# An eight-core decoder layer: two more weight panels multiplied in plain fp32 at the end, and a reordered step list

## The chip, the cores and the metric

One Trainium2 chip, all 8 cores. Each core computes 64 of the 512 output rows; nothing is exchanged between cores. The time is device microseconds of the slowest core, median over the runs. Names used: PE is TensorE, ACT is ScalarE, DVE is VectorE, POOL is GpSimd, SP is the engine that issues the weight loads.

## The reference

```python
def hybrid_layer(x, mem, ...):
    xn = rmsnorm(x, g_mix)
    proj = xn @ w_in                  # -> b,c,h | q,k,v | qi,ki,wi | qm | gates
    y_a = (b_a * causal_dwconv(c_a * h_a, conv_a_w)) @ w_a_out
    y_b = dsa_attention(rmsnorm(q), rmsnorm(k), v, qi, ki, wi) @ w_b_out   # top-128 keys by the indexer
    y_m = cross_attention(qm, memn @ w_mem_kv) @ w_m_out
    merged = gates[0] * y_a + gates[1] * y_b + gates[2] * y_m
    x = x + merged @ w_o
    up = causal_dwconv(rmsnorm(x, g_ffn) @ w_up, conv_f_w)   # 1024 -> 2 * 2816
    gate, val = jnp.split(up, 2, axis=-1)
    return x + (jax.nn.silu(gate) * val) @ w_down            # 2816 -> 1024
```

D_MODEL 1024, SEQ 512, BATCH 1, DEPTH 1, 256 memory tokens, everything fp32.

## The kernel before, in words

The weights are cut into 76 panels of 128 partitions x 2048 numbers (1 MB; some are smaller). SP loads them in order into ten buffers `raw0` to `raw9`; `place` (line 242 on) says which. A load waits until the panel that had its buffer is used up (`load_panel`, L549 on). Panels are numbered in the order of use: 0 and 1 are k, 2 and 3 qi, 4 and 5 q, 6 and 7 v, 8 and 9 qm, 10 and 11 gy, 12 to 15 km and vm, 16 to 31 c, h, b and the gates, 32 to 37 the output projections wa, wy, wm (twice), 38 to 41 wo. From 42 on it is the feed-forward part: 11 pairs j of panels, gate ("up", 2j) and value ("up", 2j+1), and 12 panels ("down", d); down panel d follows pair d+4.

A panel is used in one of two ways. **Split:** ACT copies it to an fp32r tile `whi` (L839), DVE writes the rest `wlo = raw - whi` (L1040), both in two pieces, and PE makes three fp32r matmuls of each product: hi x hi, lo x hi, hi x lo. There are four `whi`/`wlo` tiles, and ACT may write one only when PE is done with its panel of four splits before. **Whole** (function `whole`): PE multiplies the raw fp32 panel, with no work on ACT or DVE; each such matmul appears in the trace as two records. Whole before the change are the gate panels of all pairs, c and the first two gy panels.

In pair j > 0 `up_pair` weaves the two: `gate_tile` (L1233) has 128x128 of the gate panel as stationary side and 66 columns of `x2_t` as moving side, so its result is already feature-major; the value panel is the moving side of three split matmuls (L1247, L1251, L1252), its result is row-major and goes through ACT (`u_tok`, L743) and two PE transposes ("up back", L1205). Then DVE scales and convolves ("up back": L1136, L1140, L1145, L1154), ACT makes silu, DVE `hidden` (L1162), ACT and DVE split `hidden` into high and low (L875, L1167), and a down panel is four times two matmuls of 512 columns (L1482, L1483), whose stationary side is 64 high and 64 low columns of `hidden` side by side. At the end the two halves are added (L880, L1173, L1175) and stored (L611).

What sets the order is `plan()`: it writes one list of steps, and each engine walks through the whole list and does its own part of each step, in order. `product` is a PE step; `later(n, step)` puts a step behind the n-th product from there; `chain` does that for the normalisation ("chain norm", DVE L1053) and the transpose ("turn") of a k, q, qm or km block; ("split", p) is ACT's and ("split low", p) DVE's half of a split, and both stand three panels ahead of their use:

```python
        if p + N_SPLIT - 1 < len(panels) and not whole(panels[p + N_SPLIT - 1]):
            add(("split", p + N_SPLIT - 1), ("split low", p + N_SPLIT - 1))
```

Parts of the first stage that the change touches: "causal" is four DVE instructions on `far`, `score`, `work` (L1062 to L1065); "ki" makes `k_stack` (DVE rl L911, ACT L716, DVE L913); the turns of qi are read into `q_stack` by ACT (L765) and DVE (L943); PE's turns use two banks in alternation, so a turn waits until the turn two before it is read. "mg" is the transpose of half of `merged`, which wo multiplies (ACT mT_hi L781, DVE mT_lo L953).

## Time and profile before

| what | value |
|---|---|
| runs of the kernel | 324.68, 323.03, 327.32 us (median 324.68) |
| the profiled execution's own time | 322.43 us |
| its span, slowest core (core 5) | 320.6 us |
| spans of the cores | 317.2 to 320.6 us |
| busy on core 5 | PE 297.9 us (93%), DVE 263.1 (82%), ACT 193.0 (60%), POOL 28.6 (9%) |
| loaded | 84.70 MB, 265 GB/s over the span |
| mean granted clock of the cores | 0.979 to 0.991 |

The difference of 1.8 us between time and span lies around the first and the last instruction. Times in views are microseconds from the span's start. A wait in brackets behind a row is the idle time before the row's first instruction, and who ended it.

### The profile page before, as it was taken

The numbers are of one execution on the slowest core, as the hardware profiler recorded it, in microseconds if no ns is written. First come the engines' busy times: TensorE is split into PE (matmuls) and PEld (weight loads), VectorE is DVE, ScalarE is ACT, GpSimd is POOL, SyncE is SP. The second block draws the span as 40 slices with busy tenths as digits, with TensorE's granted clock in tenths as the row PEclk, the third lists the DMA queues.
The fourth block names the chain that finished last, engine by engine and source line by source line (L and its number), as shares of the span: only waits on it lengthen the run. The fifth ranks groups of instructions, "written<-read, shape, count | busy, mean of one in ns | idle before, by whom it ended". The sixth has DMA issues, their size and how long they took to land.

```text
span 320.6 us, 5386 instructions; the slowest of 8 cores (317.2 to 320.6 us)
## 1 busy us (share of the span) xinstructions
PE 297.9 (93%) x2030; PEld 235.0 (73%) x2030; DVE 263.1 (82%) x475; ACT 193.0 (60%) x322; POOL 28.6 (9%) x38
## 2 busy tenths in 40 slices
PE   8699799799999989999999999889999999999944
PEld 8699775699848985455566756546999899999822
DVE  1574886986599999898997779995577999999983
ACT  3667867972385147476589787552645566666621
POOL 2004481060010110000000000000000000000001
PEclk9999799999999999999999999999999999999997
DMA  6999999770249914999698999999989999999401
GB/s 107 326 329 322 342 299 312 296 264 0 60 155 314 311 81 112 312 329 324 245 358 289 307 323 315 336 338 355 328 300 352 323 327 331 345 333 346 160 0 34
DMA packets 13273, 85.30 MB, mean 266 GB/s; under 512 B 1532, under 2 KB 1660, under 8 KB 3904
## 3 DMA queue, kind: packets, MB, share of 16 engines
q1 hardware_dynamic: 12760, 83.83, 79.0%
q0 software_dynamic: 272, 1.05, 1.0%
q8 instruction: 16, 0.26, 0.3%
q10 hardware_dynamic: 216, 0.09, 0.1%
q14 instruction: 9, 0.07, 0.1%
HBM read 84.70 MB, written 0.26 MB: 265 GB/s over the span
## 4 chain that ended last, share of the span: by engine, by line
DVE 40%; PE 37%; DMA 10%; ACT 6%; issue 5%; SPq 1%; POOL 0%; ACTq 0%; DVEq 0%
DVE wlo L1040 21%; PE bank L1181 9%; PE bank L1182 8%; PE bank L1183 8%; DMA x_feat<-x_features 5%; DMA raw<-panel 4%; DVE taps L1145 3%; ACT whi L839 3%; DVE conv L1154 3%; PE bank L1423 3%; PE bank L1226 2%; PE bank L1205 2%; DVE work L1082 2%; PE bank L1444 2%; DVE taps L1140 1%
## 5 line engine op out<-in xcount | busy, mean ns | idle before, releaser
L1040 DVE TENSOR_TENSOR wlo<-raw,whi 128x1024 fp32r<-128x1024 f32 (+2 forms) x119 | 136.6, 1190 | 16.2 <-ACT whi L839 15.7
L839 ACT ACTIVATE whi<-raw 128x1024 fp32r<-128x1024 f32 (+2 forms) x120 | 116.4, 1022 | 8.2 <-DMA raw<-panel 4.7
L1233 PE MATMUL bank<-x_t,raw 128*128 128x66 f32 x352 | 54.2, 251 | 0.9 <-DVE x_t L967 0.6
L1233 PEld LDWEIGHTS bank<-x_t,raw 128*128 128x128 f32 x352 | 51.5, 190 | 1.2 <-DVE x_t L967 0.7
L1181 PE MATMUL bank<-whi,xn_hi 128*128 128x256 f32 x128 | 37.1, 290 | 2.8 <-DVE wlo L1031 1.5
L1182 PE MATMUL bank<-whi,xn_lo 128*128 128x256 f32 x128 | 36.7, 287 | 0.0
L1183 PE MATMUL bank<-wlo,xn_hi 128*128 128x256 f32 x128 | 36.6, 286 | 0.0
L1181 PE MATMUL bank<-whi,xo_hi 128*68 128x512 f32 (+2 forms) x96 | 35.0, 369 | 0.0
L1182 PE MATMUL bank<-whi,xo_lo 128*68 128x512 f32 (+2 forms) x96 | 33.9, 357 | 0.0
L1183 PE MATMUL bank<-wlo,xo_hi 128*68 128x512 f32 (+2 forms) x96 | 33.9, 356 | 0.0
L1181 PEld LDWEIGHTS bank<-whi,xn_hi 128*128 128x128 f32 x128 | 24.8, 194 | 3.5 <-DVE wlo L1031 1.7
L1182 PEld LDWEIGHTS bank<-whi,xn_lo 128*128 128x128 f32 x128 | 24.9, 195 | 0.2
L1247 PE MATMUL bank<-whi,xo_hi 128*66 128x256 f32 x80 | 25.0, 312 | 0.0
L1251 PE MATMUL bank<-whi,xo_lo 128*66 128x256 f32 x80 | 25.0, 312 | 0.0
L1183 PEld LDWEIGHTS bank<-wlo,xn_hi 128*128 128x128 f32 x128 | 24.9, 194 | 0.0
L1252 PE MATMUL bank<-wlo,xo_hi 128*66 128x256 f32 x80 | 22.6, 282 | 0.0
L661 POOL TENSOR_TENSOR c_stats<-c_stats,m_half 128x8 f32<-128x8 f32 (+3 forms) x8 | 16.4, 2051 | 57.3 <-DVE c_stats L905 57.3
L1181 PEld LDWEIGHTS bank<-whi,xo_hi 128*68 128x68 f32 (+1 forms) x96 | 13.2, 138 | 10.3 <-issue 3.2
L824 ACT ACTIVATE silu<-conv 128x128 f32<-128x128 f32 x11 | 3.4, 311 | 28.5 <-DVE conv L1154 28.5
L1181 PE MATMUL bank<-whi,memn_hi 128*128 128x256 f32 x64 | 18.6, 291 | 0.0
L1183 PEld LDWEIGHTS bank<-wlo,xo_hi 128*68 128x68 f32 (+1 forms) x96 | 13.2, 138 | 6.7
L1182 PE MATMUL bank<-whi,memn_lo 128*128 128x256 f32 x64 | 18.0, 281 | 0.0
(212 smaller groups left out, 565.6 us busy)
## 6 DMA issues: line engine op xcount, KB each, us to landing
raw<-panel SPq DMA_DIRECT2D x71, 1024.0 KB, 11.0
raw<-panel SPq DMA_DIRECT2D x4, 512.0 KB, 11.8
x_tok<-x SPq DMA_DIRECT2D x4, 512.0 KB, 18.7
raw<-panel SPq DMA_DIRECT2D x2, 592.0 KB, 22.0
x_feat<-x_features SPq DMA_DIRECT2D x1, 1024.0 KB, 17.6
mem_feat<-mem_features SPq DMA_DIRECT2D x1, 1024.0 KB, 19.3
mem_tok<-mem POOLq DMA_DIRECT2D x1, 1024.0 KB, 13.3
x_feat<-x_features SPq DMA_DIRECT2D x2, 256.0 KB, 5.9
```

Source lines behind the costliest of these rows:

```text
L661: pool.tensor_tensor(st[:, 16:16 + n], st[:, 8:8 + n], m_half[0:rows, 0:n], ALU.pow).then_inc(c_pow, 1)
L839: act.activation(whi[split_at[p] % N_SPLIT][:, sl], raw[place[p]][:, sl], ACT.Copy)\
L1040: dve.tensor_tensor(wlo[at][:, sl], raw[place[p]][:, sl], whi[at][:, sl], ALU.subtract)\
L1145: dve.scalar_tensor_tensor(taps[:, at], up_t[:, i * UPR + 1:i * UPR + 1 + OWN], col(tap_f(1, (i // 2) * FT + 2 * j + i % 2)), taps[:, at], ...
L1154: dve.scalar_tensor_tensor(conv[:, j % 2, at], up_t[:, i * UPR + 2:i * UPR + 2 + OWN], col(tap_f(2, (i // 2) * FT + 2 * j + i % 2)), taps[ ...
L1181: pe.matmul(o, a[0], b[0], start=start, stop=False)
L1182: pe.matmul(o, a[1], b[0], start=False, stop=False)
L1183: return pe.matmul(o, a[0], b[1], start=False, stop=stop)
L1233: return pe.matmul(ps[:, c * UPR:(c + 1) * UPR], w[:, k, c * P:(c + 1) * P], x2_t[:, k, :], start=start, stop=stop)
L1247: pe.matmul(tb[0:UPR, 0:COLS], x2_hi[:, k, :], w[0][:, k, :], start=k == 0, stop=False)
L1251: pe.matmul(tb[0:UPR, 0:COLS], x2_lo[:, k, :], w[0][:, k, :], start=False, stop=False)
L1252: last = pe.matmul(tb[0:UPR, 0:COLS], x2_hi[:, k, :], w[1][:, k, :], start=False, stop=k == KD - 1)
```

## The change

At the end of the list: the value panel of the last pair ("up", 21) and the down panel of the pair before it, ("down", 9), become whole. The last pair then makes 16 gate and 16 value tiles in one bank, has no `u_tok` and no transposes; down panel 9 is multiplied by plain `hidden` as a 64-column stationary side, and `hidden` of pair 9 is not split. The splits of panels 74 and 75 stand together behind product down 6, and silu, hidden and the split of `hidden` of pair 10 get places of their own.

In the first part: norm, features and split steps of the k stage are spread otherwise, and the factors and the gained rows are made in one step "scales"; the position row is added to `far` early ("positions"), "causal" keeps two of its four instructions (the mask, and one that adds it to `far`) and stands ahead of product ki; splits 7, 8 and 9 move from ahead of q and v to behind the first three products of v; the chain norm of km comes one product earlier; for wa, wy and wm the DVE half of the split three panels ahead comes behind the product and its readers; the turn of the second half of merged comes one product earlier; SP loads the core's own rows ahead of panel 3.

```diff
+LAST_PAIR = FT // 2 - 1
 def whole(panel):
-    return panel[0] == "up" and panel[1] % 2 == 0 or panel in (("gy", 0), ("gy", 1), ("c", 0), ("c", 1))
+    return panel[0] == "up" and (panel[1] % 2 == 0 or panel[1] == FT - 1) or panel == ("down", FT // 2 - 2) or panel in (("gy", 0), ("gy", 1), ("c", 0), ("c", 1))
...
     def chain(key):
-        later(2, ("chain norm", key))
+        later(1 if key[0] == "km" else 2, ("chain norm", key))
...
                     if (b, half) == (1, 0):
-                        add(("norm", 0), ("norm", 1))
+                        add(("positions",), ("norm", 0), ("norm", 1))
                     if (b, half) == (2, 0):
-                        add(("norm", 2), ("norm", 3), ("split", 2), ("split low", 2))
+                        add(("norm", 2))
                     if (b, half) == (2, 1):
-                        add(("features", 4), ("norm", TB))
+                        add(("norm", 3), ("split", 2), ("split low", 2))
                     if (b, half) == (TB - 1, 0):
-                        add(("split", 3), ("split low", 3))
+                        add(("features", 4), ("norm", TB), ("split", 3), ("split low", 3))
                     if (b, half) == (TB - 1, 1):
-                        add(("split", N_SPLIT), ("split low", N_SPLIT))
+                        add(("scales",), ("split", N_SPLIT), ("split low", N_SPLIT))
...
-        if p + N_SPLIT - 1 < len(panels) and not whole(panels[p + N_SPLIT - 1]):
-            add(("split", p + N_SPLIT - 1), ("split low", p + N_SPLIT - 1))
+        ahead = p + N_SPLIT - 1
+        late = panels[p:ahead] in (panels[4:7], panels[5:8], panels[6:9])
+        late = late or ahead > len(panels) - 3
+        low_behind = kind in ("wa", "wy", "wm")
+        if ahead < len(panels) and not whole(panels[ahead]) and not late:
+            add(("split", ahead), *[("split low", ahead)] * (not low_behind))
...
+                if (kind, i) == ("v", 0) and t < 3:
+                    add(("split", p + 1 + t), ("split low", p + 1 + t))
...
+                add(("causal",))
                 product("product", ("ki",), 0)
                 later(1, ("turn", ("qi", 0)), ("turn", ("qi", 1)))
-                add(("causal",))
...
             if kind == "wm":
-                later(1 + i, ("turn", ("mg", i)))
+                later(1, ("turn", ("mg", i)))
+            if not whole(panels[ahead]):
+                add(("split low", ahead))
...
                 if j < FT // 2 - 1:
                     later(3, ("hidden", j))
+                if j < FT // 2 - 2:
                     later(4, ("hidden high", j), ("hidden low", j))
-                else:
-                    later(1, ("silu", j))
-                    later(2, ("hidden", j), ("hidden high", j), ("hidden low", j))
         else:
             product("down", i)
+            last = FT // 2 - 1, len(panels) - 2
+            if panels[p - 1] == ("up", 2 * last[0] + 1):
+                add(("split", last[1]), ("split", last[1] + 1), ("silu", last[0]), ("split low", last[1]))
+            if panels[p - 2] == ("up", 2 * last[0] + 1):
+                add(("hidden", last[0]), ("hidden high", last[0]), ("split low", last[1] + 1), ("hidden low", last[0]))
...
-            load_panel(3)
             load_tokens(TB)
+            load_panel(3)
...
                     link(dve.tensor_scalar(score[:, :], far[:, :], 0.0, MASKED, ALU.is_lt, ALU.mult))
-                    link(dve.tensor_scalar(work[:, :], far[:, :], 0.0, FAR, ALU.is_lt, ALU.mult))
-                    link(dve.tensor_tensor(far[:, :], far[:, :], work[:, :], ALU.add))
+                    link(dve.scalar_tensor_tensor(far[:, :], score[:, :], FAR / MASKED, far[:, :], ALU.mult, ALU.add))
...
                     j = key[1]
+                    if j == LAST_PAIR:
+                        p = panel_at["up", 2 * j + part]
+                        pe.wait_ge(raw_landed[place[p]], 16 * filled[p])
+                        for c in range(2):
+                            for k in range(KD):
+                                last = gate_tile(ps, j, c, k, (part, c, k) == (0, 0, 0), (part, c, k) == (1, 1, KD - 1), part)
+                        last.then_inc(panel_used if part == 0 else bank_ready, 1)
+                        return
...
+                    if whole(panels[p]):
+                        pe.wait_ge(hid_done, pair + 1)
+                        pe.wait_ge(raw_landed[place[p]], 16 * filled[p])
+                        for c in range(n_k):
+                            for half in range(2):
+                                last = pe.matmul(s_bank[half][0:OWN, :], hidden[:, pair % 2, c * OWN:(c + 1) * OWN],
+                                                 whole_panel(p)[:, c, half * 512:half * 512 + 512], start=False, stop=False)
+                        last.then_inc(panel_used, 1)
+                        continue
```

## Rows read from the trace of the kernel before

**Rows 1.** The page, part 2: busy tenths in 40 slices of 8.0 us.

```profile
PE   8699799799999989999999999889999999999944
DVE  1574886986599999898997779995577999999983
DMA  6999999770249914999698999999989999999401
```

**Rows 2.** Waits of PE, whole span: total us, times, longest us.

```profile
PE bank L1205 <- DVE qn L1053: 3.0, 2, 1.9
PE bank L1205 <- DVE q_stack L943: 1.8, 1, 1.8
PE bank L1181 <- DVEq L957: 1.5, 1, 1.5
PE bank L1205 <- DVE merged L930: 0.9, 1, 0.9
```

**Rows 3.** Timeline of PE, last pair and the down panels behind it.

```profile
294.01 0.39 PE L1233 MATMUL bank<-x_t,raw 128*128 128x66 f32 x2
...
299.65 0.40 PE L1482 MATMUL bank<-whi,hl_b 128*128 128x512 f32 x1
...
301.51 0.28 PE L1205 MATMUL bank<-ident,u_tok 66*128 66x66 f32 x2
...
306.71 0.50 PE L1482 MATMUL bank<-whi,hl_b 128*128 128x512 f32 x1 [1.12 <-DVE hl_b L1167]
...
312.27 0.80 PE L1482 MATMUL bank<-whi,hl_b 128*128 128x512 f32 x1 [3.42 <-DVE hl_b L1167]
```

**Rows 4.** Timeline of DVE, last 21 us.

```profile
299.37 4.62 DVE L1040 TENSOR_TENSOR wlo<-raw,whi 128x1024 fp32r<-128x1024 f32 x4
...
306.58 0.42 DVE L1136 TENSOR_TENSOR up_t<-bank,row_r 128x264 f32<-128x264 f32 x1
...
308.29 0.87 DVE L1154 SCALAR_TENSOR_TENSOR conv<-up_t,cst,taps 128x64 f32<-128x64 f32 x4
...
315.24 0.68 DVE L1173 TENSOR_TENSOR x<-x,bank 64x512 f32<-64x512 f32 x1 [2.10 <-PE bank L1483]
```

**Rows 5.** Timeline of PE, first half of gate panel 42, which has nothing woven in.

```profile
221.52 1.89 PE L1233 MATMUL bank<-x_t,raw 128*128 128x66 f32 x16
223.25 0.41 PE L1205 MATMUL bank<-ident,x 68*128 68x68 f32 x4
```

**Rows 6.** Timeline of PE, two whole panels of 512-column matmuls (gy).

```profile
90.84 7.03 PE L1226 MATMUL bank<-raw,xo 128*68 128x512 f32 x16
```

**Rows 7.** Timeline of ACT, 48 to 57 us.

```profile
48.20 2.01 ACT L839 ACTIVATE whi<-raw 128x1024 fp32r<-128x1024 f32 x2 [3.04 <-DMA raw<-panel]
...
54.19 0.69 ACT L753 ACTIVATE kT<-bank,cst 128x512 f32<-128x512 f32 x1
```

**Rows 8.** Timeline of DVE, 55 to 60 us.

```profile
55.43 0.42 DVE L1063 TENSOR_SCALAR score<-far 68x512 f32<-68x512 f32 x1
...
56.35 0.69 DVE L1065 TENSOR_TENSOR far<-far,work 68x512 f32<-68x512 f32 x1
```

**Rows 9.** Timeline of PE at the second turn of qi.

```profile
54.93 0.41 PE L1205 MATMUL bank<-ident,qi_tok 68*32 68x68 f32 x4 [0.34 <-ACT kT L753]
```

**Rows 10.** Windows: length, busy us of PE, PEld, DVE, ACT, POOL; granted clock; DMA; GB/s.

```profile
30.00:40.00 10.00, 8.14 (x56) 7.93 (x56) 7.81 (x21) 9.17 (x24) 5.95 (x7) 0.83 1.02 333
...
60.00:61.00 1.00, 1.00 (x8) 0.95 (x9) 0.97 (x2) 1.00 (x3) 0.00 (x0) 1.00 0.78 152
...
313.00:314.00 1.00, 1.00 (x4) 0.81 (x3) 0.14 (x1) 0.00 (x0) 0.99 (x1) 0.50 0.00 0
```

**Rows 11.** Timelines of DVE and of PE around the first product of wa.

```profile
192.16 2.36 DVE L1040 TENSOR_TENSOR wlo<-raw,whi 128x1024 fp32r<-128x1024 f32 x2 [0.91 <-ACT whi L839]
...
193.06 0.39 PE L1181 MATMUL bank<-whi,yb_hi 128*68 128x512 f32 x1
```

**Rows 12.** The page, part 5: weight loads of the 128x66 tiles, busy us, mean ns of one.

```profile
L1233 PEld LDWEIGHTS bank<-x_t,raw 128*128 128x128 f32 x352 | 51.5, 190 | 1.2 <-DVE x_t L967 0.7
```

More of the change, by code:

```diff
@@ L279, in completes @@
             return {("wo", key[1]): True, ("wo", 2 + key[1]): key}
-        if kind == "up":
+        if kind == "up" and key[1] < LAST_PAIR:
             return {("up", pair): True, ("up", pair + 1): ("rows turned", key)}
@@ L294, in hybrid_layer @@
             turns.append(s[1])
-        elif s[0] == "product" and s[1][0] == "up" and s[2] == 1:
+        elif s[0] == "product" and s[1][0] == "up" and s[1][1] < LAST_PAIR and s[2] == 1:
             turns.append(s[1])
@@ L641, in _ @@
                         .then_inc(n_rstd, 1)
-                elif step == ("copy factors",):
+                elif step == ("load memory",):
                     pool.wait_ge(n_sum, TB)
@@ L1057, in _ @@
                     after_turn(step[1])
-                elif kind == "causal":
+                elif kind == "positions":
                     dve.wait_ge(pool_const, 8)
@@ L1165, in _ @@
                     j = step[1]
-                    dve.wait_ge(h_hi, j + 1)
+                    dve.wait_ge(h_hi, parts_upto(j))
                     dve.tensor_tensor(hl(2 * j)[:, :, OWN:2 * OWN],
@@ L1228, in own_rows_whole, with gate_tile @@
                 return last
-            def gate_tile(ps, j, c, k, start, stop):
-                w = whole_panel(panel_at["up", 2 * j])
-                return pe.matmul(ps[:, c * UPR:(c + 1) * UPR], w[:, k, c * P:(c + 1) * P], x2_t[:, k, :], start=start,
+            def gate_tile(ps, j, c, k, start, stop, side=0):
+                w = whole_panel(panel_at["up", 2 * j + side])
+                return pe.matmul(ps[:, (2 * side + c) * UPR:(2 * side + c + 1) * UPR], w[:, k, c * P:(c + 1) * P], x2_t[:, k, :], start=start,
                                  stop=stop)
@@ L1446, in _ @@
                     last.then_inc(o_ready, 1)
-                elif kind == "up back":
+                elif kind == "up back" and step[1] < LAST_PAIR:
                     j = step[1]
```

24 lines of the change are left out of this document (13 added, 11 removed).

## The prediction

> **What bounds the kernel now.** I read the page's slices first, then the waits of PE, then the timelines around each wait. The slices [rows 1] show PE at 9 tenths in most of them, with dips to 6 to 8 in the front and 4 in the last two, and DVE close behind from slice 11 on. The waits of PE name what is left: 4.5 us in two waits at the end of the feed-forward part [rows 3], and in the first two thirds five waits on DVE of 0.9 to 1.9 us [rows 2] (the "qn" row holds two, 1.9 and 1.1). So the body of the kernel costs what PE costs, and time can be won in two kinds of places: the tail, and the gaps in front. The weight stream [rows 1] is over in slice 38 of 40, some 20 us ahead of the end, so the tail does not wait for loads.
>
> **The tail, where it stands now.** The last pair's product starts at 294.01, and the down panels follow from 299.65 [rows 3]. Eight matmuls of a down panel take 301.51 - 299.65 = 1.86 us. PE then runs out of operands: 1.12 us before 306.71 and 3.42 us before 312.27, both for `hl_b`. Behind the second wait it works at a granted clock of 0.50, its 1.2 GHz level [rows 10]. DVE is why: four pieces of split low (panels 71 and 72) from 299.37 for 4.62 us, two more for panel 73, and only at 306.58 the convolution of the last pair, whose input was ready at about 301.8 [rows 3, 4]. The final additions start at 315.24 [rows 4].
>
> **The tail after the change.** Off DVE go split low 69 and 73, 4.62 / 2 = 2.31 us each, and the high/low split of pair 9; off ACT two copies of a panel (2.01 us each [rows 7]) and `u_tok`. On PE it costs:
> - The last pair: 32 tiles of 128x66, two records each, 64 records. Nothing is woven in, so the nearest row is the half panel that stands alone [rows 5]: 16 records between 221.52 and 223.25, 0.108 us each; by the printed duration, 1.89 us, 0.118. I take 0.11, near the first, which is how the tiles really follow each other: 64 x 0.11 = 7.1 us (6.9 to 7.6), against 299.65 - 294.01 = 5.64 before [rows 3].
> - Down panel 9: 4 plain matmuls, 8 records. By the plain panels of gy it is 7.03 / 16 = 0.44 us each [rows 6], so 3.5 us, against 1.86. A stationary side of 64 instead of 68 columns should change nothing; I allow 3.3 to 3.8.
>
> PE in a row, if nobody makes it wait: 294.0 + 7.1 = 301.1; down 6, 7, 8 three times 1.86, 306.7; down 9 to 310.2; down 10 another 0.93; two of the four matmuls of down 11, 0.47, and the first half of the output is complete at 311.6. Before, it was at 315.24. That is -3.6 us (-2.8 to -4.0). The rest of the tail (additions, store) is DVE's and the queue's and moves along.
>
> Does DVE keep up? Taking no credit for split low 69: up back 9 ends at 299.4, split low 71 and 72 at 304.0, hidden 9 (0.3) 304.3. Its reader, down 9, starts at 306.7. Up back 10 takes 309.16 - 306.58 = 2.6 us [rows 4], to 306.9, then silu in parallel with split low 74 (two half pieces, 1.3 us), hidden, high, half a split low, low: 309.5. Down 10 wants it at 310.2. The cover is 0.7 us here, and 3 us if the removed split low 69 is credited. If it went, PE would wait by the difference, and hardly at half clock. ACT may write `whi` of panel 75 only when down 6 is done (303), ahead of silu 10, which wants 306: covered too. PE now waits for raw 69 and 73 itself; the loads end in slice 38, before 304 [rows 1], 73 is wanted at 306.7.
>
> **The front.** Part by part.
>
> *k and qi.* With norm 3, split 2 and features 4 one product later, the chain norms of k stand in DVE's list ahead of features 4, and the 1.9 us wait before the first turn of k goes; so does the half-clock stretch right behind it (30 to 40 us: granted 0.83, so 3.4 us at 0.50, 1.7 us of work [rows 10]). PE arrives some 3.5 us earlier. But it meets something that does not move: ACT stands 3.04 us for the load of panel 6, until 48.20, and then does, in order, split 6, qi_tok, k_stack and the read of turn k01 at 54.19 [rows 7], and PE's second turn of qi waits for that read, now by 0.34 us [rows 9]. The step list has split 6 in the same place, and the stream is at full share up to there [rows 1]; the order of the core's rows and panel 3 changes no byte ahead of it. So the 3.5 us turn into a longer wait there. Worse, causal (0.42 and, by the row of the addition that it replaces, 0.69 us [rows 8]; 1.15 with the gap) now sits between the chain norm and rl in DVE's list, where it is on this path; before, it ran behind k_stack. PE goes on at 54.9 + 1.15 = 56.1 instead of 54.93. What is won comes behind: ACT and DVE no longer do split 7 ahead of `q_stack`, so the 1.8 us wait [rows 2] goes. Product q:1 is twelve 512-column matmuls of 0.233, 2.8 us, and with the turn it ends at 59.1 instead of the 59.95 at which PE went on before: -0.9 us. Bounds: all of 1.8 us won if causal slips into a DVE gap; 0 if ACT is late too.
>
> Now the clock. PE's wait ahead of 56.1 is about 4.5 us (0.34 + 3.5 + 1.15 = 5.0, less some 0.5 that it waits earlier for features 4). Of the waits seen, one of 1.9 us was followed by half clock, one of 1.8 us was not (60 to 61 us: 1.00 [rows 10]), and the 3.42 us wait was [rows 3, 10]. 4.5 is longer than all of these; I take the half-clock stretch, as long as the one of before: +1.7 us. Together +0.8 (-0.9 without it).
>
> The Trainium skill bears on this: "TensorE: Matmul & The Clock Gate", section "Why this matters for your kernels", wants no longer idle gaps between bursts of matmuls, since the clock falls back to its lower level. By that rule alone the time is the forecast; by the 1.8 us wait alone [rows 2, 10] it is the first rival. The 3.42 us wait sides with the rule, and no run shows 4.5 us.
>
> *Splits 7 to 9* move into product v, where nothing is gained; DVE and the loads have slack at 64 to 96 us (slices 9 to 12: DMA 7, 0, 2, 4 tenths [rows 1]). The loads of panels 11 to 13, which wait for those raw buffers, start later, into those empty slices. 0, with 0 to +0.5.
>
> *km.* The chain norm comes one top-k round (1.5 us) and one reduction earlier, its factor is there, and the second "qn" wait, 1.1 us [rows 2], goes: -1.1. Behind it PE is the bound up to 190, so it stays won.
>
> *wa, wy, wm.* DVE is the bound here. Before, it starts split low 35 at 192.16; now the reader of product wa comes first, and that ends on PE at 193.06 [rows 11]. The same work follows up to `mT_lo`, 0.9 us later, and split low 40 and 41 both stand ahead of `mT_lo` of the second half. The turns come earlier and wait less (0.9 [rows 2]), but wo's second half waits for that `mT_lo` (L957, 1.5 [rows 2]), which comes 0.9 later: +0.9 (0 to +1.5).
>
> **Sum:** against the profiled execution's own 322.43 us: -3.6 + 0.8 - 1.1 + 0.9 = -3.0, 319.4 us. That execution lies 2.2 us under the median of the three runs, 324.68; taken from the median, **321.7 us**.
>
> **Rivals.**
> 1. *PE keeps its full clock after the wait at 56.* Then -3.6 - 0.9 - 1.1 + 0.9 = -4.7: 320.0. For it: the 1.8 us wait; against it: the 3.42 one. Chance 0.22.
> 2. *The front closes all its gaps.* The load of panel 6 is no pin, because ACT's place in the list matters more than I think, and the mg waits go as well: 1.9 + 1.7 + 1.8 + 1.1 + 0.9 + 1.5 = 8.9, and the tail's 3.6: 312.2; half of that front, 316.6. For it: each wait is named in the list; against: the load at 48.20 [rows 7]. Chance 0.12.
> 3. *More half-clock stretches.* At 210 to 217 PE now has two waits of about 1.5 us; were the clock to fall behind both, +3.4: 325.1. Against it: the 1.8 us wait that left the clock whole [rows 2, 10]. Chance 0.10.
> 4. *Slower: weight loads in series.* In the last pair nothing lies between the 128-column fp32 loads. The price per record decides: from 0.16 us the gain of the tail is gone, and at 0.30, the printed load of 0.19 [rows 12] and the 0.11 one after the other, 64 records take 19 us, 12 more: 334. Against it: the same loads fit in 0.108 a record [rows 5]. Chance 0.04, most of it near 330.
> The forecast has 0.47; 0.05 is left for the tail not gaining (324 to 325).
>
> **Numbers.** Range 317.5 to 325.0: it leaves out the better part of rival 2 and rival 4. A measurement of this kernel can tell about 2% from no change, 6.5 us. Faster by more (under 318.2) is most of rival 2: 0.13. Slower by more (over 331.2): 0.03. Within 2%: 0.84.
>
> **What would show it.** Right: 64 records of L1233 at the end in about 7.1 us; down 9 in 3.5; no PE wait over 1 us between the last pair and the end, granted clock 1.0 there; the final additions 3.6 us sooner after the last pair's start. A wait of 4 to 5 us before the second turn of qi, with 0.50 behind it; no waits on `q_stack` and at km; the L957 wait as long as before or longer. Wrong: panel 6 split before 48 us, or PE past the second turn of qi before 55; a `hl_b` wait left; 0.16 us or more per record.

## The result, and the profile after

The changed kernel takes 321.09 us in the median (20 runs) against 324.29 us for the kernel before on the same chip (20 runs); the ratio is 0.9916, 95% interval 0.9892 to 0.994. Forecast: 321.7 us, less than the 2% that count as faster. The ratio alone, taken of 324.29, is -2.7 us, with an interval of -1.9 to -3.5. So the total came out near the forecast, though not all of its steps were right. (In some executions a die runs at a lower clock throughout; they are in no ratio here, and where few others are left the table below lists the times of those others in place of a median.)

The cores view, after: the fastest core, and the slowest, core 2, from which the views are where no other core is named.

```profile
core 1: 315.1 us, clock 0.989
core 2: 318.9 us, clock 0.992
```

The waits of PE, after (total us, times, longest us). They answer to [rows 2]: `qn` and `q_stack` are gone, the turn of qi has taken their place, and of the two waits of the merge stage one is longer (1.7, was 0.9) and the other as good as unchanged (1.7, was 1.5). No `hl_b` wait of the tail is left. The wait for `wlo` (L1055) stands at 18.17 us, among the first products of k; before, the same wait was 1.4 us on core 5. Over the cores it is 0.6 to 1.8 us before and 0.65 to 3.2 after; the prediction doesn't name it, and no run tries it by itself.

```profile
PE bank L1221 <- ACT kT L769: 3.9, 1, 3.9
PE bank L1197 <- DVE wlo L1055: 2.9, 1, 2.9
PE bank L1221 <- DVE merged L946: 1.7, 1, 1.7
PE bank L1197 <- DVEq L973: 1.7, 1, 1.7
```

Timeline of PE around the second turn of qi, after; it answers to [rows 9].

```profile
52.73 0.40 PE L1221 MATMUL bank<-ident,qi_tok 68*32 68x68 f32 x4
57.00 0.41 PE L1221 MATMUL bank<-ident,qi_tok 68*32 68x68 f32 x4 [3.87 <-ACT kT L769]
...
57.73 0.63 PE L1199 MATMUL bank<-wlo,xo_hi 128*68 128x512 f32 x1
58.16 0.63 PE L1197 MATMUL bank<-whi,xo_hi 128*68 128x512 f32 x1
...
61.13 0.39 PE L1198 MATMUL bank<-whi,xo_lo 128*68 128x512 f32 x1
...
61.94 0.48 PE L1435 MATMUL bank<-k_stack,q_stack 96*68 96x512 f32 x1
```

PE stands 3.87 us, and from 57.73 to 61.13 the matmuls of one product follow each other at 0.43 us and not at 0.23: 3.4 us at half clock. The windows show the same as a granted clock (the number ahead of the DMA share): 0.88 and 0.95 are 1.2 and 0.5 us of full clock lost.

```profile
50.00:60.00 10.00, 6.13 (x30) 3.60 (x28) 6.20 (x9) 5.46 (x12) 0.00 (x0) 0.88 0.99 328
60.00:70.00 10.00, 10.00 (x73) 8.92 (x72) 5.33 (x8) 6.13 (x11) 1.85 (x2) 0.95 0.07 31
```

What PE waits for there is a chain through the panel's load, DVE and ACT. First the timeline of ACT, after, which answers to [rows 7]:

```profile
49.10 2.01 ACT L855 ACTIVATE whi<-raw 128x1024 fp32r<-128x1024 f32 x2 [2.29 <-DMA raw<-panel]
...
54.95 1.28 ACT L732 ACTIVATE k_stack<-rl 32x512 fp32r<-32x512 f32 x2 [2.86 <-DVE rl L927]
56.26 0.69 ACT L769 ACTIVATE kT<-bank,cst 128x512 f32<-128x512 f32 x1
```

Then that of DVE, after, which answers to [rows 8]. The two steps of `causal` (L1080, L1081) stand between the key's norm and `rl`; `rl` comes 1.17 us after the norm's end would allow.

```profile
52.47 0.68 DVE L1068 TENSOR_TENSOR qn<-bank,c_stats 128x512 f32<-128x512 f32 x1
53.07 0.41 DVE L1080 TENSOR_SCALAR score<-far 68x512 f32<-68x512 f32 x1
53.52 0.69 DVE L1081 SCALAR_TENSOR_TENSOR far<-score,far 68x512 f32<-68x512 f32 x1
54.24 0.68 DVE L927 TENSOR_TENSOR rl<-bank,rl 32x512 f32<-32x512 f32 x1
```

The tail on PE, after; it answers to [rows 3]. No row has a wait.

```profile
295.35 7.31 PE L1249 MATMUL bank<-x_t,raw 128*128 128x66 f32 x64
...
308.26 3.65 PE L1502 MATMUL bank<-raw,hidden 128*64 128x512 f32 x8
311.83 0.50 PE L1517 MATMUL bank<-whi,hl_b 128*128 128x512 f32 x1
```

The tail on DVE, after, which answers to [rows 4]. The convolution's input is taken at 304.69 behind one group of split low; before, at 306.58.

```profile
299.94 4.62 DVE L1055 TENSOR_TENSOR wlo<-raw,whi 128x1024 fp32r<-128x1024 f32 x4
304.49 0.28 DVE L1178 TENSOR_TENSOR hidden<-silu,conv 128x128 f32<-128x128 f32 x1
304.69 0.42 DVE L1152 TENSOR_TENSOR up_t<-bank,row_r 128x264 f32<-128x264 f32 x1
...
310.23 0.28 DVE L1183 TENSOR_TENSOR hl_b<-hidden,hl_b 128x128 fp32r<-128x128 f32 x1
313.54 0.68 DVE L1189 TENSOR_TENSOR x<-x,bank 64x512 f32<-64x512 f32 x1 [3.03 <-PE bank L1518]
```

**The ledger.** It divides the span at the start, the first indexer product (61.94 above), the first matmul of wa, the first tile of up, the last pair (its transposes, which begin 0.12 us ahead of the L1249 row), all on PE, and the final additions on DVE. All times in us, one profiled execution each; "slowest" is core 5 before and core 2 after.

| stage | forecast | slowest core | mean of 8 cores |
|---|---|---|---|
| to the first indexer product | +0.8 | 60.36 to 61.94: +1.58 | 59.27 to 59.23: 0.0 |
| to wa (km is in here) | -1.1 | 129.93 to 128.59: -1.34 | 129.92 to 128.63: -1.3 |
| wa to up (the merge) | +0.9 | 31.23 to 32.34: +1.11 | 31.24 to 32.33: +1.1 |
| up to the last pair | 0 | 72.37 to 72.36: 0 | 72.53 to 72.80: +0.3 |
| the tail | -3.6 | 21.35 to 18.31: -3.04 | 20.72 to 18.31: -2.4 |
| sum | -3.0 | -1.7 | -2.4 |

The medians say -3.2. The second and third stage are the same on all cores to 0.1 us, so their rows can be trusted. The +0.3 of the fourth is clock: cores 4, 5 and 7 have 3.4 us at half clock from 223 to 225 us on, behind a wait of 0.59 us for `x_t`, and need 73.5 us where the other five need 72.4; before, core 3 alone had it. Windows of core 4, after:

```profile
220.00:230.00 10.00, 9.07 (x69) 8.81 (x68) 4.12 (x10) 4.46 (x9) 0.55 (x1) 0.83 1.01 341
```

The first stage differs between the cores of one execution by up to 4.5 us (57.5 to 61.9 after, 58.0 to 60.5 before), and one profiled execution says little about it. Six profiled executions of kernels with the changed front as it is (this one, front_only, down_only, value_only, mg_first and low_front below) have a mean over the cores of 58.1 to 59.9 us, two with the old front (before, tail_only) 59.3 and 59.7. So the front's first stage is worth nothing that this spread of 1.8 us lets one see.

### The profile page after: what moved, and what is told of

Its sections match the earlier page's. It is cut to its first block, busy times and chain, and to the rows that moved or that the text cites. A ratio compares the mean times of both kernels' runs of the same rounds, so it can differ in the third digit from the quotient of the medians.

```text
span 318.9 us, 5381 instructions; the slowest of 8 cores (315.1 to 318.9 us)
## 1 busy us (share of the span) xinstructions
PE 299.3 (94%) x2036; PEld 234.8 (74%) x2036; DVE 258.7 (81%) x469; ACT 188.8 (59%) x316; POOL 25.3 (8%) x38
## 4 chain that ended last, share of the span: by engine, by line
PE 63%; DVE 17%; DMA 9%; ACT 6%; issue 2%; SPq 1%; POOL 0%; ACTq 0%; DVEq 0%
PE bank L1197 11%; PE bank L1199 11%; PE bank L1198 11%; DVE wlo L1055 10%; PE bank L1249 7%; DMA x_feat<-x_features 5%; PE bank L1242 4%; DMA raw<-panel 4%; PE bank L1517 3%; PE bank L1518 3%; PE bank L1448 3%; PE bank L1221 2%; ACT whi L855 2%; PE bank L1469 2%; PE bank L1268 2%
## 5 line engine op out<-in xcount | busy, mean ns | idle before, releaser
L1055 DVE TENSOR_TENSOR wlo<-raw,whi 128x1024 fp32r<-128x1024 f32 (+2 forms) x115 | 131.8, 1189 | 16.5 <-ACT whi L855 16.1
L855 ACT ACTIVATE whi<-raw 128x1024 fp32r<-128x1024 f32 (+2 forms) x116 | 112.6, 1022 | 12.5 <-DMA raw<-panel 7.6
L1249 PE MATMUL bank<-x_t,raw 128*128 128x66 f32 x384 | 56.5, 256 | 0.9 <-DVE x_t L983 0.6
L1249 PEld LDWEIGHTS bank<-x_t,raw 128*128 128x128 f32 x384 | 54.0, 190 | 1.3 <-DVE x_t L983 0.7
L1198 PEld LDWEIGHTS bank<-whi,xn_lo 128*128 128x128 f32 x128 | 24.1, 189 | 0.2
L1199 PEld LDWEIGHTS bank<-wlo,xn_hi 128*128 128x128 f32 x128 | 24.1, 188 | 0.0
L1267 PE MATMUL bank<-whi,xo_lo 128*66 128x256 f32 x72 | 22.5, 312 | 0.0
L1263 PE MATMUL bank<-whi,xo_hi 128*66 128x256 f32 x72 | 22.5, 312 | 0.0
L1268 PE MATMUL bank<-wlo,xo_hi 128*66 128x256 f32 x72 | 20.3, 282 | 0.0
L1199 PE MATMUL bank<-wlo,memn_hi 128*128 128x256 f32 x64 | 18.0, 281 | 0.0
```

Source lines behind the costliest of these rows:

```text
L855: act.activation(whi[split_at[p] % N_SPLIT][:, sl], raw[place[p]][:, sl], ACT.Copy)\
L1055: dve.tensor_tensor(wlo[at][:, sl], raw[place[p]][:, sl], whi[at][:, sl], ALU.subtract)\
L1198: pe.matmul(o, a[1], b[0], start=False, stop=False)
L1199: return pe.matmul(o, a[0], b[1], start=False, stop=stop)
L1249: return pe.matmul(ps[:, (2 * side + c) * UPR:(2 * side + c + 1) * UPR], w[:, k, c * P:(c + 1) * P], x2_t[:, k, :], start=start, stop=stop)
L1263: pe.matmul(tb[0:UPR, 0:COLS], x2_hi[:, k, :], w[0][:, k, :], start=k == 0, stop=False)
```

## The experiments

Twelve kernels, in three groups that shared a chip each. Every edit is on the changed kernel, lines as the diff ahead of the prediction has them. Ratios are to the kernel before, runs in turn on the same chip, with the 95% interval. Per-stage times are those of the ledger, over the 8 cores of the profiled execution; the second turn of qi is taken at its own first record, on cores without a wait too. No interval here reaches a gain of 2% but that of three_busy and, with few times, those of k_back and three_edits.

| kernel | median us | ratio |
|---|---|---|
| tail_only | 322.11 | 0.9922 (0.9883 to 0.9962) |
| front_only | 323.45 | 0.9968 (0.9933 to 1.0002) |
| busy_gap | 320.42 | 0.9860 (0.9817 to 0.9903) |
| causal_back | 320.40 | 0.9849 (0.9803 to 0.9896) |
| down_only | 320.40 | 0.9874 (0.9837 to 0.9910) |
| value_only | 322.41 | 0.9940 (0.9910 to 0.9970) |
| mg_first | 320.57 | 0.9881 (0.9836 to 0.9927) |
| low_front | 321.46 | 0.9923 (0.9890 to 0.9956) |
| k_back | 320.33, 322.71 | 0.9914 (0.9769 to 1.0059) |
| splits_back | 322.31 | 0.9937 (0.9881 to 0.9993) |
| three_edits | 318.85, 321.73 | 0.9876 (0.9720 to 1.0032) |
| three_busy | 317.64, 318.00, 319.70 | 0.9819 (0.9724 to 0.9914) |

A row that lists its times rests on two or three of them, against three of the kernel before; its interval is wide accordingly.

**tail_only and front_only: the two halves alone.** tail_only takes every edit of the front back; front_only takes the tail's back.

```
 # front_only
-LAST_PAIR = FT // 2 - 1
+LAST_PAIR = FT // 2
...
-    return panel[0] == "up" and (panel[1] % 2 == 0 or panel[1] == FT - 1) or panel == ("down", FT // 2 - 2) or ...
+    return panel[0] == "up" and panel[1] % 2 == 0 or ...
...
```

> The two whole panels and the tail order of the change, with the first part and the wa/wy/wm stage as before. Theory (tail -3, front a small loss): from the start of the last pair to the final additions 18.2 us, as in the changed kernel, against 21.2 before; the waits of before in the front (qn 1.9 and 1.1, q_stack 1.8, merged 0.9, L957 1.5) are all there again, and the time is 3.0 to 3.6 us under before, ratio 0.989 to 0.991, so not slower than the whole change (0.9916). Rival (the reordered front carries the gain): ratio 0.995 or more.

> The reordered first part and wa/wy/wm stage, with the panels and the tail of before. Theory: second turn of qi at about 57 us, half-clock stretch behind it, no q_stack wait, merged wait 1.7 and mT_lo wait 1.7; last pair starts 0.5 to 1.5 us later than before, the tail takes 21.2 us; ratio 1.001 to 1.004. Rival (the front gains): ratio 0.996 or less.

Measured: the tail alone gives 0.9922, the front alone 0.9968; the whole change has 0.9916. Tail_only has the tail at 18.31 us on every core, as the whole change has. Front_only has km's -1.3 and the merge's +1.1, and 20.8 to 21.4 in the tail. So what can be shown to be won is the tail's, and the front, the longer part of the diff, is worth nothing that this measurement can tell: its interval ends at 1.0002. Both expectations were missed by a little: the tail gives -2.5 us (-1.2 to -3.8) and not -3.0 to -3.6, and the front, expected at a loss (1.001 to 1.004), has -1.0 us (0 to -2.2). Of km's -1.3 one can say that it is km's: that stage takes 128.6 us in every kernel with the change of km, also where the splits (splits_back), the k part (k_back) or causal (causal_back) are taken back, and 129.9 in the two without it.

**down_only and value_only: which panel makes the tail.**

```
 # down_only
-LAST_PAIR = FT // 2 - 1
+LAST_PAIR = FT // 2
...
-    return panel[0] == "up" and (panel[1] % 2 == 0 or panel[1] == FT - 1) or panel == ("down", FT // 2 - 2) or ...
+    return panel[0] == "up" and panel[1] % 2 == 0 or panel == ("down", FT // 2 - 2) or ...
...
-        late = late or ahead > len(panels) - 3
...
 # value_only
-    return panel[0] == "up" and (panel[1] % 2 == 0 or panel[1] == FT - 1) or panel == ("down", FT // 2 - 2) or ...
+    return panel[0] == "up" and (panel[1] % 2 == 0 or panel[1] == FT - 1) or ...
...
```

In down_only the last splits, silu and the split of `hidden` have their old places again too; value_only keeps the new ones. So "the value panel" below means the panel together with this order of steps; no run parts the two.

> The changed kernel with the last value panel split and woven in again (transposes, u_tok and the old order of the last splits are back); down panel 9 stays whole. Its tail by rows of before and after: last pair 5.6 us instead of 7.1; DVE has split low 69 back, but not 73, so the last split of hidden is ready about 15.9 us after the last pair's start, PE is there after 15 us. Theory: from the last pair's start to the final additions 17.6 to 18.2 us, no longer than the 18.2 of the whole change, since DVE's relief by the value panel was not wanted; time equal to the changed kernel's within 0.6 us, ratio 0.989 to 0.993. Rival (both panels are needed): 19 us or more, ratio 0.994 or more.

> The changed kernel with down panel 9 split again (and hidden of pair 9 in high and low); the last value panel stays whole. Theory: split low 73 stands in front of the last convolution, the last hl_b comes about 2.5 us later than in the changed kernel, and PE, which is 1.7 us sooner through down 9, waits 2.5 to 3.5 us for it, perhaps at half clock afterwards: 19.0 to 20.3 us from the last pair's start to the additions against 18.2; ratio 0.994 to 0.998. Rival (the value panel alone carries the gain): 18.2 us or less, no hl_b wait.

Measured, us from the last pair to the additions, mean of the cores: neither panel plain 21.22 (front_only), the value panel alone 20.10, the down panel alone 17.68, both 18.31. By these the plain down panel is worth 3.5 us by itself, and the plain value panel 1.1 us without it. The kernel before, whose tail has the same steps as that of front_only, has 20.72, so both figures may be 0.5 us less. With the down panel plain, the value panel costs 0.63 us: there each kernel has the same time on all eight cores to 0.04 us. The rows show why. With the down panel alone, PE in down_only (core 3) waits twice for a short time, at full clock:

```profile
306.98 3.65 PE L1499 MATMUL bank<-raw,hidden 128*64 128x512 f32 x8
311.28 0.50 PE L1514 MATMUL bank<-whi,hl_b 128*128 128x512 f32 x1 [0.66 <-DVE hl_b L1180]
...
313.36 0.50 PE L1514 MATMUL bank<-whi,hl_b 128*128 128x512 f32 x1 [0.36 <-POOL wlo L667]
```

That is 1.0 us of waits, which the plain value panel takes away for 1.5 to 1.6 us more of PE in the last pair. With the value panel alone (value_only, core 0) the last pair takes its 7.3 us, and PE then stands still for 2.72 us; in the list the low split of the down panel again stands ahead of the operand that it waits for:

```profile
294.39 7.31 PE L1249 MATMUL bank<-x_t,raw 128*128 128x66 f32 x64
...
311.95 0.50 PE L1517 MATMUL bank<-whi,hl_b 128*128 128x512 f32 x1 [2.72 <-DVE hl_b L1183]
```

So of the two panels in the title the value panel is one that the tail would have been 0.63 us better without. The totals say the same by their middle, 0.9874 against 0.9916, but their intervals overlap.

**causal_back: the mask's two steps behind the turns of qi again.**

```
-                add(("causal",))
                 product("product", ("ki",), 0)
                 later(1, ("turn", ("qi", 0)), ("turn", ("qi", 1)))
+                add(("causal",))
```

> The changed kernel, with the two causal instructions behind product ki again (DVE then runs them behind k_stack). Theory: k_stack, the read of turn k01 and PE's second turn of qi come 1.1 to 1.2 us earlier, the wait there is shorter by as much, q_stack is still ready in time; 0.8 to 1.2 us under the changed kernel, ratio 0.988 to 0.989 (more if the shorter wait leaves the clock whole). Rival (DVE's 1.1 us is not on that path, or comes back as a wait for q_stack): second turn of qi within 0.3 us of the changed kernel's, or a q_stack wait of about 1 us, ratio 0.9916.

Measured: 0.9849, 320.40 us. DVE in causal_back (core 2) goes from the key's norm to `rl` in 0.6 us, where the changed kernel needs 1.77 (52.47 to 54.24 above):

```profile
51.03 0.68 DVE L1068 TENSOR_TENSOR qn<-bank,c_stats 128x512 f32<-128x512 f32 x1
51.63 0.67 DVE L927 TENSOR_TENSOR rl<-bank,rl 32x512 f32<-32x512 f32 x1
```

So the 1.15 us that the prediction charged for causal's place are there. The second turn of qi comes at 51.6 to 55.4 after a wait of 0 to 3.3 us (after: 53.4 to 57.0 after 0 to 4.5), and the first indexer product at 57.12 in the mean, where the whole change has 59.23. Six cores have 3.4 us from the one to the other, two 4.9; in the change it is three and five. The 57.12 lie 1.0 us below the lowest of the six executions with the changed front (58.1 to 59.9), but three_edits below, with the same place of causal, has 58.53: what the stage wins beyond the 1.15 us is not told apart from its spread. The interval of the ratio, 0.9803 to 0.9896, only touches that of the change, 0.9892 to 0.994: probably faster than the change, by about 2 us; the two were not run side by side.

**busy_gap: ten plain 128x128 matmuls on the constant tile, which nobody reads, ahead of the second turn of qi.**

```
+                    if step[1] == ("qi", 1):
+                        keep_busy(10)
                     do_turn(step[1])
```

> The changed kernel, with 10 matmuls of identity by identity (about 3 us, result unused) on PE ahead of the second turn of qi, where it waits 2 to 4 us. Theory (the wait costs the clock): granted clock 1.00 between 50 and 70 us instead of 3.4 us at 0.50, product q:1 in 2.8 us instead of 4.4, and the time 1.0 to 1.7 us under the changed kernel's: ratio to before 0.986 to 0.989. Rival (the clock there is given back later, or falls anyway): ratio 0.9916 or above, and 0.50 is still seen between 55 and 65 us.

Measured: 0.9860, 320.42 us. PE in busy_gap (core 2): 20 records fill 2.3 us of the gap, and everything behind it follows at 0.23 us.

```profile
52.05 0.40 PE L1221 MATMUL bank<-ident,qi_tok 68*32 68x68 f32 x4
52.29 2.45 PE L1204 MATMUL bank<-ident 128*128 128x128 f32 x20
54.57 0.40 PE L1221 MATMUL bank<-ident,qi_tok 68*32 68x68 f32 x4
...
57.95 0.48 PE L1437 MATMUL bank<-k_stack,q_stack 96*68 96x512 f32 x1
```

From the turn to the indexer product 3.38 us on seven cores. The eighth, core 5, has 2.17 us of wait left behind its ten matmuls and 4.9 us; core 6 has the same 2.17 us and keeps its clock. The clock's step of the prediction is confirmed by this: take most of the idle time away and leave all else, and the 0.43 us matmuls go. The stage as a whole was not seen to gain: the first indexer product stands at 59.12 us in the mean (after: 59.23), as the second turn of qi comes at 55.55 (after: 54.84). So the ratio, which is as expected and whose interval overlaps that of the change, is not accounted for by the profiled execution.

**k_back and splits_back: the rest of the front in two parts.** k_back puts norm 3, split 2, features 4 and the scales back into their old places, and token block 4 behind panel 3; causal has all its four instructions again, but stays ahead of ki. Splits_back puts the splits of panels 7 to 9 back ahead of the two products of q and the first of v.

```
 # k_back
-                        add(("positions",), ("norm", 0), ("norm", 1))
+                        add(("norm", 0), ("norm", 1))
...
-                        add(("norm", 2))
+                        add(("norm", 2), ("norm", 3), ("split", 2), ("split low", 2))
...
-                        add(("norm", 3), ("split", 2), ("split low", 2))
+                        add(("features", 4), ("norm", TB), ("own rows",))
...
 # splits_back
-        late = panels[p:ahead] in (panels[4:7], panels[5:8], panels[6:9])
-        late = late or ahead > len(panels) - 3
+        late = ahead > len(panels) - 3
...
-                if (kind, i) == ("v", 0) and t < 3:
-                    add(("split", p + 1 + t), ("split low", p + 1 + t))
```

> The k part of the list and the offsets' and scales' places go back to the kernel before (norm 3, split 2, features 4, the positions inside causal, token block 4 behind panel 3); splits 7 to 9, causal ahead of ki, km, mg and the tail stay as in the changed kernel. Theory (the place before the second turn of qi is pinned by panel 6's load and by causal): the 1.9 us wait before the first turn of k and the half clock behind it come back, PE reaches the second turn of qi some 3.5 us later and waits there by about 1.5 us (0.2 to 0.8 as before, plus 1.15 to 1.5 for causal), with full clock behind it on most cores, so 3.4 to 3.6 us from that turn to the first indexer product; that turn itself starts within 0.5 us of the changed kernel's, and the whole is the same or up to 1.2 us faster: 319.5 to 321.3. Rival (the k part really gains its 3.5 us): the second turn of qi starts 2 us or more later, and the time is 322.5 to 324.

> The splits of panels 7 to 9 go back to their places ahead of ki and q, out of product v. My step said that with them the wait for q_stack went: expected is that it comes back, 1.0 to 1.8 us ahead of the first indexer product, on the cores with full clock behind the turn of qi, so 5.0 to 5.5 us from the second turn of qi to the first indexer product on all cores and none at 3.4; on the cores with half clock the extra time hides part of it. Time 321.5 to 322.5. Rival (causal's move away from behind k_stack is what frees q_stack): 3.4 to 3.6 us stay on some cores and the time is 321.

Measured for k_back: the second turn of qi comes at 55.04 in the mean, against 54.84 with the whole change, so reaching it earlier had won nothing: the place is pinned. The wait there falls from 2.5 to 0.6 us in the mean, none of the eight cores has half clock behind it (3.38 us to the indexer product on each), and that product comes 0.8 us sooner in the mean, 58.42, which is within the spread of that stage. The ratio, 0.9914 with an interval of 0.977 to 1.006, tells nothing against the change. One part of what I expected was wrong in kind: the wait at the first turn of k, which the prediction took from the profiled core, is not on every core. In k_back cores 2 and 5 have it (2.95 and 2.67 us), with half clock behind it, cores 6 and 7 have 1.0 us with full clock, and cores 0, 1, 3 and 4 have 0.4 us of it or none. PE of core 2, and then the windows of cores 2 and 1:

```profile
35.84 1.11 PE L1221 MATMUL bank<-ident,qn 128*128 128x128 f32 x4 [2.95 <-DVE qn L1069]
```

```profile
30.00:40.00 10.00, 7.05 (x50) 6.86 (x49) 7.52 (x22) 9.80 (x24) 6.77 (x7) 0.83 1.02 332
...
30.00:40.00 10.00, 10.00 (x92) 10.00 (x91) 8.47 (x23) 10.00 (x23) 5.99 (x8) 1.00 1.01 357
```

It was so before the change too: only cores 1 and 5, the two slowest, had the 0.83 of [rows 10], and cores 0, 3, 4 and 7 had no such wait.

Measured for splits_back: 0.9937. From the turn to the indexer product 3.79 to 4.22 us on the four cores with full clock, 4.88 to 6.04 on the others, and none at 3.4. So the splits do hold up `q_stack`, but by 0.4 to 0.8 us (3.79 and 4.22 less 3.38), not the 1.0 to 1.8 expected; before the change the same distance was 4.95 to 5.43. PE's wait there, at its longest (core 5), and then the timeline of ACT (core 1), with the split between kT and q_stack:

```profile
58.87 0.66 PE L1218 MATMUL bank<-ident,qn 128*128 128x128 f32 x4 [0.61 <-DVE q_stack L956]
```

```profile
53.77 0.69 ACT L766 ACTIVATE kT<-bank,cst 128x512 f32<-128x512 f32 x1
54.35 2.00 ACT L852 ACTIVATE whi<-raw 128x1024 fp32r<-128x1024 f32 x2
56.25 1.61 ACT L778 ACTIVATE q_stack<-bank 32x272 fp32r<-32x272 f32 x4
```

The remainder of the old 1.8 us is probably causal's, which no longer stands on DVE between k_stack and q_stack here. That is reckoned, not run by itself; with the splits gone, causal_back (two of the four old instructions) has no such wait on any core.

**mg_first and low_front: where the merge loses its 1.1 us.** In mg_first the low split of panel 41 goes behind the first product of wo, so that DVE writes `mT_lo` of the second half first. (The expectation of three_edits calls it panel 43; the edit is the same.) In low_front all low splits of wa, wy and wm go back ahead of their products, and only the turns stay early.

```
 # mg_first
-        low_behind = kind in ("wa", "wy", "wm")
+        low_behind = kind in ("wa", "wy", "wm") or (kind, i) == ("wo", 0)
...
+            if i == 0:
+                add(("split low", ahead))
 # low_front
-        low_behind = kind in ("wa", "wy", "wm")
+        low_behind = False
...
-            if not whole(panels[ahead]):
-                add(("split low", ahead))
```

> The changed kernel, with split low 41 behind product wo 0, so behind mT_lo of the second half in DVE's list. Theory (two split lows stand ahead of mT_lo, and PE waits for it): the 1.67 us wait of L1197 on mT_lo shrinks to 0 to 0.3, the next wait (the x2 turn, behind split low 43) grows by 0.3 to 0.6, the last pair starts 1.1 to 1.4 us earlier relative to product wa; ratio 0.987 to 0.988. Rival (DVE's total work is the bound there, so the order gives nothing): the same distance from product wa to the last pair.

> The changed kernel, with the DVE half of the splits ahead of wa, wy and wm in front of the product again, as before the change (the turn of merged stays one product early). Theory: DVE starts split low 35 about 0.9 us earlier, mT_lo of the second half comes 0.9 to 1.1 us earlier: 25.4 us from product wa to wo's second half as before the change, against 26.5; ratio 0.988 to 0.989. Rival (the low split behind the readers helps): 26.5 us or more, and the merged wait in the first half is back at 0.9.

Measured for mg_first: 0.9881, an interval that overlaps the change's. From wa to up 31.26 us on six cores (after: 32.33), 32.0 on cores 0 and 4. The wait on `mT_lo` is gone, and of its 1.7 us 0.6 come back one stage on, at x (core 6):

```profile
212.40 0.44 PE L1223 MATMUL bank<-ident,merged 68*128 68x68 f32 x4 [1.79 <-DVE merged L948]
220.39 0.44 PE L1223 MATMUL bank<-ident,x 68*128 68x68 f32 x4 [0.60 <-DVE x L952]
```

For low_front my expectation was missed: 0.9923 and 32.59 us in the mean, no better than the change. Three cores have 31.6, with the `mT_lo` wait gone as meant, and five have 33.2. Core 1 is one of the five; its PE:

```profile
212.79 0.44 PE L1219 MATMUL bank<-ident,merged 68*128 68x68 f32 x4 [1.89 <-DVE merged L944]
...
213.79 0.63 PE L1195 MATMUL bank<-whi,mT_hi 128*68 128x512 f32 x1
214.22 0.63 PE L1196 MATMUL bank<-whi,mT_lo 128*68 128x512 f32 x1
```

Behind that wait the clock falls for 3.4 us, and 1.6 us is just the difference between 33.2 and 31.6. So the order was better and the clock took it back. The changed kernel, after its wait of 1.7 us there, has such a stretch on one core, and it costs nothing. Windows of core 1, after, and then PE's waits there:

```profile
205.00:210.00 5.00, 3.27 (x16) 1.78 (x15) 4.97 (x6) 2.06 (x3) 0.00 (x0) 0.95 0.99 346
210.00:215.00 5.00, 4.93 (x16) 2.53 (x15) 4.85 (x6) 1.09 (x2) 0.00 (x0) 0.71 1.00 347
```

```profile
208.33 0.44 PE L1221 MATMUL bank<-ident,merged 68*128 68x68 f32 x4 [1.73 <-DVE merged L946]
221.80 0.44 PE L1249 MATMUL bank<-x_t,raw 128*128 128x66 f32 x2 [0.59 <-DVE x_t L983]
```

Core 2 of that kernel has full clock there and a second wait, of 1.67 us for `mT_lo`; core 1 has half clock and no second wait, and both need 32.33 us. DVE sets the end of the stage, and the slower matmuls only fill what would be the next wait. k_back shows the same on four cores: half clock from 208 to 212 us on, and 32.3 us all the same. Where the `mT_lo` wait is gone (cores 0 and 4 of mg_first), the stretch costs 0.7 us, and where no wait is left behind it (low_front) 1.6.

**three_edits and three_busy: what seemed worth keeping, together.** three_edits is down_only, causal_back and mg_first in one. three_busy adds keep_busy(6) ahead of the second turn of qi.

> Three edits on the changed kernel together: the last pair's value panel split again (the down panel stays plain), causal behind the turns of qi, and the low split of panel 43 behind the first product of wo. If they add: -0.6 in the tail, -1.1 at the second turn of qi with half clock on fewer cores, -1.1 between wa and up: 2.8 us less than the changed kernel on the same chip, 318.2 (317.4 to 319.0). Rival (what is won in front is taken back by the loads, or by the slowest core, which has other waits): 319.5 or more.

> The same with six plain matmuls on the constant tile ahead of the second turn of qi (a product that nobody reads), about 2.6 us, which lie inside the wait. The clock theory: every core has 3.4 to 3.6 us from the second turn of qi to the first indexer product, none 4.9; 0 to 1 us below the run without them, for the slowest core by up to 1.6. Rival: no difference, or more where the wait is shorter than 2.6 us on a core and the matmuls come on top: same or 1 us more.

Measured: three_edits 0.9876, with an interval up to 1.0032 that tells nothing; the profiled execution took 318.85 us. Stage by stage, in the mean of the cores: 58.53 us to the indexer product (-0.7 to the whole change, within that stage's spread), 31.54 from wa to up (-0.8), 17.68 in the tail (-0.63): 2.1 us in all, against 2.8 expected. What is missing is clock again: three cores have 4.9 to 5.8 us behind the turn of qi, and three 32.0 us in the merge. three_busy has 0.9819 (0.9724 to 0.9914), the lowest ratio of the study, but from three times against three, and takes 317.64 us in its fastest run. Its expectation of full clock on all cores was missed, and the fault is the experiment's: I reckoned 2.6 us for six matmuls, and they take 1.55. PE of core 1:

```profile
50.28 1.55 PE L1203 MATMUL bank<-ident 128*128 128x128 f32 x12
53.71 0.41 PE L1220 MATMUL bank<-ident,qi_tok 68*32 68x68 f32 x4 [1.88 <-ACT kT L768]
```

A wait of 1.88 us is left, and cores 1, 3 and 7, which have it, all have 4.9 us behind it; the other five have 0 to 1.1 us of wait and 3.4. That a version beats the kernel before by about 1% or more is shown by causal_back, busy_gap, down_only and three_busy, each with its whole interval below 0.992; which of them is the fastest is open, as their intervals overlap.

## Why the prediction was right, and which of its steps were not

- **The tail (forecast -3.6, measured -3.04 on the slowest core, -2.4 in the mean of the cores).** The mechanism was right: all `hl_b` waits go and PE works through at full clock. The sizes: the last pair 302.47 - 295.35 = 7.12 us (forecast 7.1), the down panel 311.83 - 308.26 = 3.57 (3.5), no wait behind it (cover was reckoned at 0.7 to 3 us). Mis-sized are two small terms. Down 6, 7 and 8 take 302.47 to 308.26, 5.79 us and not 5.58: the first matmul is followed after 0.32 us and the last after 0.33, not after 0.23. And from the last panels to the additions 1.71 us pass and not 1.4: the sixth matmul starts at 313.10 and takes 0.40 us, and the additions follow at 313.54, where the forecast counted six times the distance of two matmuls. Together 0.5 of the missing 0.56. The smaller mean comes from the kernel before: its core 5 had 21.35 us in the tail, the eight cores 20.72.
- **What the tail's sum did not ask** is whether both edits were needed. The prediction counted off DVE's load 2.31 us for each of the two panels, as if each bought the same. It named a cover of 3 us with split low 69 credited, and the value panel was what bought it; without the value panel (down_only) the waits are 1.0 us, cheaper than its 1.5 us on PE.
- **The second turn of qi (forecast at 56.1 after about 4.5 us, half clock behind it, +0.8 in all).** The wait (3.87 us, `kT`), the half clock (3.4 us), the pin at panel 6's load and causal's 1.15 us are all there. The turn came at 57.00, since the panel landed at 49.1 and not at 48.20, so the slowest core lost 1.58 us. Over eight cores the wait is 0 to 4.5 us, only five have the half clock, and the mean of the stage moved by 0.0. The step that failed is that I read one core's front as everybody's: what was to lengthen this wait, the end of the `qn` wait at the first turn of k and of the half clock behind it, could be won on some cores only: before, the half clock was on cores 1 and 5 alone, and four cores had no such wait.
- **"The q_stack wait goes" because of splits 7 to 9.** It went. The splits account for 0.4 to 0.8 us of it; I had given them the whole 1.8.
- **km (-1.1):** -1.3. **Splits 7 to 9 in product v (0):** 0; the stage takes 128.6 us with them there and without (splits_back).
- **wa, wy, wm (+0.9):** +1.1, and the reason given, `mT_lo` 0.9 us later on DVE, is the one that mg_first confirms. That the merge's turns would "wait less" was wrong: the `merged` wait is 1.7 us, was 0.9. **Up to the last pair (0):** +0.3 in the mean, from the half clock at 223 us on three cores; it has no term in the sum.
- **Rival 1 (the clock stays)** holds on three of eight cores, but two of them (1 and 5) have 0.2 us of wait or none; only core 7 keeps its clock behind a real one, 2.76 us. **Rival 3 (half clock at 210 to 217)** holds on one, behind the first of the two waits. Its price was wrong too: in this order of steps it costs nothing, because DVE is late anyway; in low_front a stretch costs 1.6 us. **Rival 2** needed the pin to give way; k_back shows that it does not. **Rival 4** is refuted by 64 records in 7.12 us, 0.111 us each.
- **The base.** The medians moved by -3.2 us and the sum said -3.0. The two profiled executions, 322.43 and 320.94 us, moved by only -1.5, and the ledger by -1.7. The agreement of the sum with the medians is closer than its steps are, and in part luck: on the slowest cores the first stage cost 0.8 us more than forecast and the tail gave 0.56 less, and the 1.5 us between ledger and medians lies within what single executions differ by. The ratios of the halves say it too: the tail was forecast at -3.6 and alone gives -2.5, the front at +0.6 and alone gives -1.0, each with more than 1 us of interval to either side, so that errors of opposite sign may have met in the sum.

## What to carry over

When two panels could be made plain to unload the same engine, try each alone: here the down panel bought all of it, and the value panel paid PE's price for an engine that was hardly late any more. A step moved ahead on an engine costs where its consumer is pinned by a load, even if the step is short: here 1.15 us of mask steps stood right in the chain that ends the longest wait of the front. Before a wait on the profile's core is priced, look for it on the other cores; and a stretch of half clock is charged only up to the next wait on another engine.

## What was not expected of the hardware

- The same wait of PE is followed by half clock on some cores and not on others. At the second turn of qi, over the profiled executions of the twelve kernels but tail_only and of the changed one, all 21 waits of 3.1 to 4.45 us had half clock behind them and no wait shorter than 1.64 us had. Between them both are seen: 2.76 us in the changed kernel with it on core 0 (4.94 us to the indexer product) and without on core 7 (3.39 us), 1.64 us with it in front_only (core 6), 2.98 without in mg_first (core 5). Where it comes behind the wait, 3.4 us of it cost 1.3 to 1.6 us up to the indexer product (splits_back left out); on some cores it begins within the wait and goes on for 6.8 us, and then up to 2.8 us are lost (front_only, core 0: 6.20 us where 3.38 is the time at full clock). I had put 0.22 on the clock staying behind a wait of 4.5 us, which no row here bears out.
- The Trainium skill, "TensorE: Matmul & The Clock Gate", section "Why this matters for your kernels", wants no long idle gaps between bursts. By that rule, shorter gaps should bring the clock back. busy_gap and k_back agree, with 7 and 8 cores out of 8 at full clock where the change has 3; but a short gap is no safe one, as the 1.64 us above show.
- A plain 128x512 fp32 matmul with hidden as the stationary side, 64 columns of it, follows at 3.57 / 8 = 0.446 us a record, as with 68 columns (0.44 [rows 6]).
